# Moving transfers, splits, transposes and dots within one decoder step that ends in an expert gather

## The diff under test

- Modulation woven into the w_in groups: before, after units 0, 2, 4, 6 one burst each; now, after units 0 and 4 two bursts together.
- Parked x comes back in four quarters, one before each group of the w_b_out product; the 1664 KB copy of the old state to the output goes in four quarters, one before each group of the w_a_out product. Before, both were issued once the modulation had ended, in the last w_in groups.
- Ahead of w_a_out and w_o, ScalarE splits each quarter of the activations once the units that read it are done, not once the whole group is done.
- Prologue: the four transposes of x go after every second pair of column groups 1 and 2 instead of every pair of group 1; state transposes and VectorE's and ScalarE's early work are moved accordingly.
- Inside the w_q product eleven dots instead of nine, at other units; the two expert choices are moved by one unit earlier and two units later.
- End: the running row sum gets its gate factor and the residual before the last row arrives, and the last row gets weight and gate in one operation.

```diff
@@ -45,7 +45,7 @@
 NM = 32
 NQ = 7
 COLS_FIRST = [NG * which + k for k in range(NG) for which in (1, 0)]
-STATES_AT = [(3, 0), (3, 2), (4, 2), (5, 2)]
+STATES_AT = [(4, 1), (4, 3), (5, 2), (6, 2)]
 REST_AT = {c: r for r, c in enumerate([2, 3, 4, 5] + [NQ * g + q for g in range(1, NG) for q in range(4)])}
 
 A_GATE, A_VAL, C_GATE, H_IN, B_GATE, GATE_A, GATE_B = 1, 0, 3, 4, 2, 5, 6
@@ -444,15 +444,20 @@
 
             pool.wait_ge(rest_pair, REST * UNITS // 2)
             pool.wait_ge(mod_folded, NMOD)
-            pool.dma_start(xT[:, :, :].rearrange("p a b -> p (a b)"), xScratch).then_inc(x_back, 16)
-
-            pool.dma_start(new_a_sample[:, 0:HA - DEC_T, :],
-                           state_a.rearrange("(b r) d -> b r d", r=HA)[:, DEC_T:HA, :]).then_inc(state_out, 16)
             pool.wait_ge(tail_saved, 16 * NG)
 
             pool.wait_ge(psum_free, NIN)
             pool.wait_ge(conv_kept, NG)
             pool.dma_start(tails[:, :, :].rearrange("p a b -> p (a b)"), tailScratch).then_inc(tail_back, 16)
+            for g in range(NG):
+                pool.wait_ge(psum_free, C_OUT + g)
+                pool.dma_start(xT[:, GC * g:GC * g + GC, :].rearrange("p a b -> p (a b)"),
+                               xScratch[:, GC * g * N:(GC * g + GC) * N]).then_inc(x_back, 16)
+            for g in range(NG):
+                pool.wait_ge(psum_free, C_OUT + NG + g)
+                pool.dma_start(new_a_sample[2 * g:2 * g + 2, 0:HA - DEC_T, :],
+                               state_a.rearrange("(b r) d -> b r d", r=HA)[2 * g:2 * g + 2, DEC_T:HA, :])\
+                    .then_inc(state_out, 16)
 
             pool.wait_ge(side_out, 3)
             pool.dma_start(new_a_prompt, outA[0:HA, :]).then_inc(new_out, 16)
@@ -521,7 +526,7 @@
                 pool.indirect_dma_start(slot, None, peer_v,
                                         bass.IndirectOffsetOnAxis(ap=idxV[:, 1, k:k + 1], axis=0))\
                     .then_inc(landed, 16)
-            pool.wait_ge(state_out, 16)
+            pool.wait_ge(state_out, 16 * NG)
 
         @block.tensor
         def _(pe):
@@ -653,8 +658,9 @@
                     pe.wait_ge(mod_out, FIRST + REST_AT[c - 3] + 1)
                 for u in range(UNITS):
                     weight_unit(c, c % 2, u)
-                    if c in REST_AT and u % 2 == 0:
+                    if c in REST_AT and u % 4 == 0:
                         rest_units(c, u // 2)
+                        rest_units(c, u // 2 + 1)
                     if c - 1 in REST_AT and u == 5:
                         rest_fold(c)
 
@@ -671,8 +677,8 @@
                     mod_pair_of(j, p)
                     if j == 0:
                         turn_par(p)
-                    if j == 1:
-                        turn_x(p)
+                    if j in (1, 2) and p in (0, 2):
+                        turn_x(2 * (j - 1) + p // 2)
                     if j > 0 and p == 1:
                         mod_fold(j - 1)
                     if 3 <= j < 7:
@@ -911,10 +917,12 @@
 
             mod_copy(0)
             mod_copy(1)
-            for u in range(RING):
-                weights(0, u)
+            weights(0, 0)
+            weights(0, 1)
             early_split(0)
             mod_copy(2)
+            weights(0, 2)
+            weights(0, 3)
             mod_copy(3)
             early_split(1)
             mod_copy(4)
@@ -1070,8 +1078,8 @@
 
             def split_after(src, ready, counts, mm):
 
-                act.wait_ge(mm_unit, mm)
                 for k in range(4):
+                    act.wait_ge(mm_unit, mm - UNITS + 2 * k + 2)
                     act.wait_ge(ready, counts[k])
                     split_part(k, src)
 
@@ -1260,11 +1268,9 @@
                 copy_round(4 + g, [(xT[:, GC * g:GC * g + GC, :], ps[:, 0:4, 0:N])])
 
             take_x(0)
+            pre_mod(0)
             take_x(1)
-            pre_mod(0)
             take_x(2)
-            take_x(3)
-            dve.wait_ge(turned_out, 8)
 
             def tokens4(t):
 
@@ -1323,24 +1329,28 @@
                 dve.wait_ge(mod_out, 2 * k + 2)
                 modulate(k, xT, SH1, SC1)
 
-            for u in range(RING):
-                weights(0, u)
+            weights(0, 0)
+            weights(0, 1)
             pre_mod(1)
+            take_x(3)
+            dve.wait_ge(turned_out, 8)
             early_modulate(0)
             split_low_part(0, 0, ybT)
-            take_states(0)
+            weights(0, 2)
+            weights(0, 3)
             pre_mod(2)
-            take_states(1)
             pre_mod(3)
             early_modulate(1)
+            take_states(0)
             split_low_part(0, 1, ybT)
+            take_states(1)
+            pre_mod(4)
             take_states(2)
-            pre_mod(4)
             weights(0, 4)
             weights(0, 5)
-            take_states(3)
             pre_mod(5)
             early_modulate(2)
+            take_states(3)
             split_low_part(0, 2, ybT)
             pre_mod(6)
             weights(0, 6)
@@ -1600,7 +1610,7 @@
                 chain.link(V.tensor_tensor(sc_, sc_, par[:, :, R_1G:R_1G + 1].broadcast_to((P, NCH, NMC)), ALU.mult))
                 chain.all()
 
-            dve.wait_ge(x_back, 16)
+            dve.wait_ge(x_back, 16 * NG)
             product(2, residual, {(0, 5): u2_factors})
             weights_ahead(3)
             residual(NG - 1)
@@ -1719,7 +1729,7 @@
                 V.scalar_tensor_tensor(out=row, in0=row, scalar=1.0, in1=uRing[3][:, :], op0=ALU.mult, op1=ALU.mult,
                                        accum_out=dots[:, 0, k:k + 1]).then_inc(dot_done, 1)
 
-            DOTS_AT = [(2, 4), (2, 5), (2, 7), (3, 0), (3, 1), (3, 3), (3, 4), (3, 6), (3, 7)]
+            DOTS_AT = [(2, 2), (2, 3), (2, 5), (2, 6), (2, 7), (3, 0), (3, 2), (3, 3), (3, 5), (3, 6), (3, 7)]
             for i in range(NG):
                 for u in range(AHEAD if i == 0 else 0, UNITS):
                     weights(C_OUT + 3 * NG + i, u)
@@ -1727,11 +1737,11 @@
                         constants()
                     if (i, u) == (1, 4):
                         early_candidates(0)
-                    if (i, u) == (1, 6):
+                    if (i, u) == (1, 5):
                         first_choice()
                     if (i, u) == (2, 0):
                         early_candidates(1)
-                    if (i, u) == (2, 2):
+                    if (i, u) == (2, 4):
                         choose(1)
                     if (i, u) in DOTS_AT:
                         first_dot(DOTS_AT.index((i, u)))
@@ -1845,17 +1855,23 @@
             mixed = uRing[0]
             for k in range(0, TOPK, 2):
                 slot, landed, count = last_row(k)
+                if k == TOPK - 2:
+                    dve.wait_ge(v_mixed, k // 2)
+                    chain.link(V.tensor_tensor(mixed[:, :], mixed[:, :], g2P[:, :], ALU.mult))
+                    chain.all()
+                    chain.link(V.tensor_tensor(mixed[:, :], mixed[:, :], x1Tok[2][:, :], ALU.add))
                 dve.wait_ge(landed, count)
                 if k == 0:
                     V.tensor_scalar(mixed[:, :], slot, wts[:, 1, 0:1], None, ALU.mult).then_inc(v_mixed, 1)
-                else:
+                elif k < TOPK - 2:
                     dve.wait_ge(v_mixed, k // 2)
                     V.scalar_tensor_tensor(out=mixed[:, :], in0=slot, scalar=wts[:, 1, k:k + 1],
                                            in1=mixed[:, :], op0=ALU.mult, op1=ALU.add).then_inc(v_mixed, 1)
-            dve.wait_ge(v_mixed, TOPK // 2)
-            chain.link(V.tensor_tensor(mixed[:, :], mixed[:, :], g2P[:, :], ALU.mult))
-            chain.all()
-            chain.link(V.tensor_tensor(mixed[:, :], mixed[:, :], x1Tok[2][:, :], ALU.add))
+                else:
+                    chain.link(V.scalar_tensor_tensor(out=slot, in0=slot, scalar=wts[:, 1, k:k + 1],
+                                                      in1=g2P[:, :], op0=ALU.mult, op1=ALU.mult))
+                    chain.all()
+                    chain.link(V.tensor_tensor(mixed[:, :], mixed[:, :], slot, ALU.add))
             take_sum(2)
             for piece in finish(2):
                 piece()
```

## What the kernel has to compute

```python
mod = jax.nn.silu(c) @ w_mod + b_mod                    # 2048 x 12288
sh1, sc1, g1, sh2, sc2, g2 = jnp.split(mod[:, None, :], 6, axis=-1)
u = x * (1 + sc1) + sh1
z = u @ w_in                                            # 2048 x 14336
a_val, a_gate, b_gate, c_gate, h, gate_a, gate_b = jnp.split(z, IN_SPLITS, axis=-1)
ya, new_a = _causal_dwconv(buf_a, a_val * jax.nn.sigmoid(a_gate), conv_a_w)      # width 31
ya = jax.nn.silu(_layernorm(ya + conv_a_b, ln_a_g, ln_a_b)) @ w_a_out
yb, new_b = _causal_dwconv(buf_b, c_gate * h, conv_b_w)                          # width 3
yb = (b_gate * yb) @ w_b_out
m = (jax.nn.sigmoid(gate_a) * ya + jax.nn.sigmoid(gate_b) * yb) @ w_o
x = _layernorm(ALPHA * x + (1 + g1) * m, ln1_g, ln1_b)
u2 = x * (1 + sc2) + sh2
f = _peer(u2.reshape(N * L, D_MODEL), w_q, sub_keys, peer_u, peer_v)
x = _layernorm(ALPHA * x + (1 + g2) * f, ln2_g, ln2_b)
# _peer, per token: 8 heads x 16 best of 16384 experts;
#   act = gelu(dot(u, peer_u[eid]));  f = sum(softmax(score) * act * peer_v[eid])
```

## Where the time went without the edit

| what | before |
|---|---|
| median of 3 runs (lowest to highest) | 2864.75 us (2856.69 to 2865.66) |
| the profiled execution: its time, its span | 2863.96 us, 2862.2 us |
| busy: PE, DVE, ACT, POOL | 84%, 61%, 23%, 30% |
| chain that ended last: PE, DMA, DVE | 51%, 35%, 7% |
| 1450 to 2800 us: DMA share, rate | 1.01, 420 GB/s |
| 0 to 200 us: PE waits for modRing loads | 35.9 us in 11 waits |
| 200 to 1300 us: longest wait of PE for a weight's low part | 6.4 us |
| xT<-x_scratch, and out_new_a_sample<-in_state_a | 2304 KB, 1664 KB, each one transfer |
| end: the last weighted row's matmuls (L878) | start 2841.20, 3.67 us |
| end: VectorE's row sum L1853 of k=12, of k=14 | start 2833.64, 2838.61, 2.35 us each |
| end: L1856, L1858, L1780 of VectorE | start 2840.99, 2843.32, 2845.53 us |

### Profiler output for the unedited kernel

How to read it: one execution, slowest core, us unless ns; L and a number is a source line. 1 busy time by engine, 2 the same in 40 slices (tenths; PEclk the granted TensorE clock), 3 DMA queues, 4 the chain that set the end, 5 groups by cost and what they waited for, 6 DMA issues and landing times.

```text
span 2862.2 us, 36942 instructions
## 1 busy us (share of the span) xinstructions
PE 2398.7 (84%) x13736; PEld 1680.2 (59%) x13736; DVE 1741.0 (61%) x3162; ACT 655.1 (23%) x911; POOL 856.9 (30%) x798
## 2 busy tenths in 40 slices
PE   5899999999998999998977777777777777777775
PEld 2599999999998999997833222222222222222222
DVE  2258768768688654546765555555575655555545
ACT  1132333333332453336320111110011101110011
POOL 3311110010110000000363545454343545454442
PEclk9899999999999999998999999999999999999998
DMA  8977785786775545543899999999999999999997
GB/s 276 348 245 270 234 272 189 241 273 196 236 257 182 177 142 168 169 156 100 324 420 422 422 421 422 422 422 422 422 422 421 394 421 422 421 422 421 422 422 287
DMA packets 209533, 910.30 MB, mean 318 GB/s; under 512 B 18629, under 2 KB 18629, under 8 KB 134149
## 3 DMA queue, kind: packets, MB, share of 16 engines
q0 software_dynamic: 111776, 713.34, 61.8%
q1 hardware_dynamic: 97611, 194.98, 21.2%
HBM read 902.09 MB, written 7.86 MB: 318 GB/s over the span
## 4 chain that ended last, share of the span: by engine, by line
PE 51%; DMA 35%; DVE 7%; issue 5%; POOL 2%; ACT 1%; POOLq 0%; DVEq 0%; SPq 0%; ACTq 0%
DMA vRing<-in_peer_v,idxV 23%; PE ps L605 13%; PE ps L609 13%; PE ps L607 12%; DMA uRow<-in_peer_u,idxU 8%; PE ps L853 6%; DMA modRing<-in_w_mod 2%; PE ps L630 2%; DVE uRow L1760 2%; PE ps L580 1%; POOL uRow L470 1%; POOL vRing L477 1%; DVE acc L1392 1%; DMA raw<-in_w_in 1%; PE ps L541 0%
## 5 line engine op out<-in xcount | busy, mean ns | idle before, releaser
L853 PE MATMUL ps<-vRing,diag 128*128 128x512 f32 x2176 | 1007.0, 606 | 354.3 <-DMA vRing<-in_peer_v,idxV 330.5
L853 PEld LDWEIGHTS ps<-vRing,diag 128*128 128x128 f32 x2176 | 394.9, 191 | 961.5 <-issue 846.2
L605 PE MATMUL ps<-actH,wH 128*128 128x288 f32 x2816 | 851.3, 302 | 26.9 <-DVE actL L1291 17.0
L607 PE MATMUL ps<-actL,wH 128*128 128x288 f32 x2816 | 836.3, 297 | 0.0
L609 PE MATMUL ps<-actH,wL 128*128 128x288 f32 x2816 | 833.6, 296 | 0.0
L1319 DVE TENSOR_TENSOR wL<-raw,wH 128x1024 fp32r<-128x1024 f32 x352 | 428.6, 1222 | 356.6 <-ACT wH L900 355.0
L605 PEld LDWEIGHTS ps<-actH,wH 128*128 128x128 f32 x2816 | 533.4, 189 | 57.9 <-issue 43.9
L900 ACT ACTIVATE wH<-raw 128x1024 fp32r<-128x1024 f32 x352 | 372.3, 1060 | 725.8 <-PE ps L609 682.6
L609 PEld LDWEIGHTS ps<-actH,wL 128*128 128x128 f32 x2816 | 535.6, 190 | 0.0
L607 PEld LDWEIGHTS ps<-actL,wH 128*128 128x128 f32 x2816 | 534.5, 190 | 0.1
L477 POOL DMA_INDIRECT vRing<-in_peer_v,idxV x272 | 329.5, 1211 | 480.2 <-PE ps L853 438.9
(11 more groups left out here) (229 smaller groups left out, 1136.1 us busy)
## 6 DMA issues: line engine op xcount, KB each, us to landing
raw<-in_w_in SPq DMA_DIRECT2D x224, 512.0 KB, 4.3
restRing<-in_w_mod POOLq DMA_DIRECT2D x128, 512.0 KB, 5.4
modRing<-in_w_mod POOLq DMA_DIRECT2D x64, 512.0 KB, 8.0
raw<-in_w_b_out SPq DMA_DIRECT2D x32, 512.0 KB, 3.7
raw<-in_w_a_out SPq DMA_DIRECT2D x32, 512.0 KB, 3.6
raw<-in_w_o SPq DMA_DIRECT2D x32, 512.0 KB, 3.6
raw<-in_w_q SPq DMA_DIRECT2D x32, 512.0 KB, 4.5
uRow<-in_peer_u,idxU POOLq DMA_INDIRECT x288, 16.4
```

The lines of the kernel that those rows point to most:

```text
L605: nc.tensor.matmul(out, wh, actH[:, kc, :], start=(kc == 0), stop=False, skip_group_check=True)
L607: nc.tensor.matmul(out, wh, actL[:, kc, :], start=False, stop=False, skip_group_check=True)
L853: mm = nc.tensor.matmul(ps[:, 4 + n, :], diag[:, k, :], vRing[:, k % 4, n * 512:(n + 1) * 512], start=(first and k == 0), stop=True, skip_ ...
```

## A guess before measuring

TensorE bounds the kernel nearly everywhere until about 1410 us, then DMA bounds the gather. The terms sum to 30 us, 29 of it taken: 2864.75 less 29 is 2836 us, range 2820 to 2850 us for 8 in 10.

## On the chip

Faster: a run takes 1.0% less time than it did.

The changed kernel took 2834.82 us, median of 4 runs (2833.33 to 2836.98), the kernel before beside it 2865.2 us (2856.69 to 2867.6). The ratio is 0.990 (95% interval 0.9878 to 0.9922): 30.4 us less.

A forecast was written before the change was run, and what follows sets the result against it.

The forecast's parts named there:

- A stall ahead of the gather shortens the end by its length: Before the DMA-bound gather, which is serial to what precedes it: removing a TensorE stall shortens the end by its whole length.
- The transfers, 8 us: Parked x and state copy collide with weight loads; in quarters, in products with half of DMA free, this goes: 8 us.
- The bursts, 6 us: Woven modulation bursts: entry and exit cost 0.2 us in all; 32 fewer entries give 6 us.
- The borders, 9 us: Two product borders where TensorE waits for the activation split, then runs slower matmuls: splitting by quarters hides both, 9 us.
- The prologue, 4 us: DMA at 0.62 of its share from 40 to 60 us: spread transposes keep the ring fuller, 4 us.
- Two more dots, 3 us: Two more early dots bring up to two rows of 2.5 us forward, on a VectorE with little room: 3 us.
- The end, 0.2 us: After the last matmuls at 2844.9 us, VectorE's four operations end at 2845.3 against 2845.5 before: 0.2 us.
- Doubled bursts that run the ring dry: Modulation-weight ring emptied each time: 1 us more wait at each of 32 bursts, 32 us lost, ending at 2874 us.

## Looking back

### Why the forecast was right

**The main cause.** TensorE bounded nearly everything up to 1410 us, and the change took stalls and the price of entering bursts off it; what follows, bound by DMA, began that much earlier. Of 30.7 us between the two traces 24.3 us come from three parts: merged modulation bursts (10.7 us), x and states moved back later and in quarters (6.5 us), activations split by quarters (7.1 us). The other 6.4 us are 3.5 of the prologue and 2.9 from w_q to the end. With one of them undone at a time, event times in the traces showed 9.5, 7.6 and 5.7 us lost by the end of the stage. In timed runs these three kernels stood at 0.9953, 0.9963 and 0.9957 of the kernel before, and the changed kernel at 0.9900 and 0.9919; each of the three intervals lies above both of its intervals. The sizes come from the traces alone.

The forecast was 29 us. The two measurements gave 30.4 and 24.0 us. That it came so near to the first is in part luck: the bursts gave 4.7 us more than forecast, and the transfers, the borders and the dots 1.5, 1.9 and 2.4 us less.

- **A stall ahead of the gather shortens the end by its length.** Right. Up to the gather 27.1 us were gained, and the gather kept them: 31.4 us ahead at the second step's weights, 30.7 at the end.
- **The transfers, 8 us.** Right in mechanism, and in size at the group they fell on; 6.5 us stayed. Parked x (2304 KB) and the state copy (1664 KB) in one piece each had held a weight load for 17.41 us, PE idled 6.4 us and ran at 1.2 GHz behind it. Put back, they held a load for 16.94 us. TensorE took 36.25 us for that group before and 28.17 us after, 8.1 us less, but in the groups around it VectorE, busy 19.9 of 20 us, took 1.5 back. The forecast had no term for that. Whether the later time or the quarters freed the load is not shown. The Trainium skill, in "DMA: Bandwidth & Descriptors", section "Queues, rings and completion order", says that each DMA engine takes turns between the queues that have work, packet by packet. By that rule a weight load shares with any bulk transfer issued from another engine, and the trace agrees: 17.4 us for a load that takes 4.3 us at the median, and it landed 0.6 us behind the state copy.
- **The bursts, 6 us.** The mechanism was right, the size was not: 10.7 us. The forecast took 0.1 us at the entry of a burst and as much at its exit, read off gaps between starts around it. It priced the burst's own matmuls too dear: the difference of a double and a single burst is 2.08 - 1.21 = 0.87 us for 32 matmuls, 0.027 us each, so of 1.21 us only 0.87 were the burst's work and 0.33 the fixed price. Thirty-two merged entries at 0.33 us are 10.7 us. With single bursts put back and nothing else changed, the steps of 0.67 us per woven group, two entries each, came back. The Trainium skill, in "TensorEngine Tiling (Array Packing)", section "Key Properties", says that changing the tiling mode drains TensorE. Bursts use the array by 32 columns and the weights by 128, so each burst is two changes of mode; the trace agrees with a fixed price that does not depend on the length of the burst. That the price is this drain no run here shows.
- **The borders, 9 us.** Right in both parts, somewhat large: 4.2 us of stalls, 1.4 to 1.5 us of slow clock behind each. Of the clock only one of the two came back when the split was undone, so 5.7 to 7.1 us. The clock behind a stall is chance in part: in that same trace 1.5 us more went behind another stall, which is as long in the changed kernel and cost nothing there. The Trainium skill, in "TensorE: Matmul & The Clock Gate", section "What's actually happening", names two levels, 1.2 and 2.4 GHz; the matmuls behind the stalls, 0.24 us apart instead of 0.133, agree.
- **The prologue, 4 us.** 3.5 us in the first pair of traces and 4.0 us on the mean of eight, two with the old prologue and six with the new. But the new one alone varied by 5.5 us, and with only the old prologue put back the median was 2836.61 us, against 2839.03 us for the changed kernel beside it. Whether this part gives anything at the end stays open.
- **Two more dots, 3 us.** Wrong as a net figure, and this is the step that missed. The gather took 2.9 us less on the mean, with two rows fetched ahead. But the w_q product was stretched by 1.7 to 2.9 us, 2.3 on the mean: TensorE waited for VectorE, VectorE for the rows and for weights, and one weight load took 12.04 us behind the gather's traffic. So 0.6 us net is left. With nine dots, and the expert choices at their old units, the kernel stood at 0.9924 of the kernel before, against 0.9900 and 0.9919 with eleven, intervals that overlap. In the first pair of traces 1.4 us of faster clock in w_q hid this. The forecast had named the tight VectorE, but not the weight loads behind the rows.
- **The end, 0.2 us.** Right: 0.17 us. TensorE's last matmuls end at 2814.50 us and VectorE, with one more operation than before behind the second to last row it mixes, at 2814.82 us. One operation less after the last row was worth nothing, as it was paid ahead of it.
- **Doubled bursts that run the ring dry**, the way to end slower, did not come: loads of the woven modulation land in 6.9 us at the median instead of 5.4 us, and no wait of PE for them stands in the trace between 200 and 1300 us.

### What to carry to other kernels

Where short matmuls of another array shape are woven into a stream of large ones, take them in as few bursts as their ring holds: here each entry cost 0.33 us, with 32 and with 64 matmuls. Issue bulk transfers that nobody awaits in pieces, in a stage with free DMA time, since in a single piece, among loads that TensorE was close to waiting for, they held one up for 17 us; quarters of the state copy still held loads up to 11.1 us, where TensorE had weights in hand. Before prefetching for a stage bound by DMA inside a stage bound by TensorE, price the weight loads there: of what the gather gained, the product lost about three quarters.

### What the runs showed of the hardware

- The price of entering and leaving a burst is fixed: 0.33 us, in 32 matmuls (1.21 us in all) and in 64 (2.08 us).
- After a stall of about 3 us TensorE fell to 1.2 GHz at one product border and not at the next in the same trace, 1.5 us of difference. Behind one idle time of 2.3 us the same 32 matmuls took 2.15 us in one trace and 3.68 us in another. So two traces differ by that much at places that no edit touched. The first w_q group took 28.67 or about 30.0 us.
- The prologue of one and the same order ended between 152.30 and 157.76 us in six traces, while the 660 us of woven products behind it repeated to 0.02 us between traces of the same order. Event times in a trace can settle parts of 2 us that timed medians, 2834.82 and 2839.03 us for the same kernel on two chips, cannot.
